# A two-pass decoder layer on eight cores: the first pass's input by token tile, its stages in other slots, and the second pass's end with other buffers

**Trace summary.** The page is one execution under the profiler, slowest core; times in us unless marked ns, Lnnn a source line. Parts: engine busy times, 40 slices in busy tenths (PEclk is TensorE's granted clock), DMA queues, the critical chain, the costliest instruction groups (busy, mean ns, idle before and its releaser), DMA issues.

```text
span 2361.5 us, 37295 instructions; the slowest of 8 cores (2332.0 to 2361.5 us)
## 1 busy us (share of the span) xinstructions
PE 2062.8 (87%) x14360; PEld 1374.7 (58%) x14360; DVE 932.7 (39%) x1599; ACT 657.0 (28%) x1196; POOL 112.1 (5%) x206
## 2 busy tenths in 40 slices
PE   0967895898999756999876899999999999999997
PEld 0555574666666544666542466666666666666664
DVE  3744535525455424753222233333333333333255
ACT  3446453455464412311111132200120012002221
POOL 1000000000000000000000000000000000000000
PEclk9988997999999887999987999999999999999999
DMA  9574785664433397537899735666666666666522
GB/s 227 101 141 109 159 161 103 119 119 81 77 68 63 90 190 206 78 66 130 139 157 167 138 72 103 144 121 137 130 141 130 139 125 131 134 134 125 109 74 97
DMA packets 72110, 291.40 MB, mean 123 GB/s; under 512 B 13294, under 2 KB 26734, under 8 KB 48514
## 3 DMA queue, kind: packets, MB, share of 16 engines
q0 software_dynamic: 34592, 191.56, 47.3%
q1 hardware_dynamic: 37346, 97.45, 14.6%
HBM read 449.61 MB, written 31.18 MB: 204 GB/s over the span
## 4 chain that ended last, share of the span: by engine, by line
PE 72%; DMA 14%; DVE 5%; ACT 5%; issue 3%; SPq 0%; DVEq 0%; ACTq 0%; POOLq 0%
PE ps L1033 19%; PE ps L1052 14%; PE ps L469 9%; PE ps L884 5%; PE ps L1019 5%; PE ps L1073 5%; PE ps L865 5%; DMA stg<-xT 4%; DMA o_mv<-ost 3%; PE ps L477 2%; DMA X<-xpT 2%; DMA hs<-cv 2%; DVE xc L1604 1%; DMA hs<-ck 1%; PE ps L531 1%
## 5 line engine op out<-in xcount | busy, mean ns | idle before, releaser
L1033 PE MATMUL ps<-hq,hs 128*128 128x347 bf16 (+1 forms) x3072 | 453.9, 311 | 0.0
L1033 PEld LDWEIGHTS ps<-hq,hs 128*128 128x128 bf16 x3072 | 300.3, 98 | 152.7
L469 PE MATMUL ps<-xn,hs 128*128 128x347 bf16 (+1 forms) x2256 | 357.8, 318 | 21.6 <-ACT xrb L1128 6.2
L1052 PE MATMUL ps<-hG,hs 128*128 128x347 bf16 (+1 forms) x2304 | 340.3, 311 | 0.0
L469 PEld LDWEIGHTS ps<-xn,hs 128*128 128x128 bf16 x2256 | 222.5, 100 | 140.1 <-issue 26.2
L1052 PEld LDWEIGHTS ps<-hG,hs 128*128 128x128 bf16 x2304 | 225.3, 98 | 114.6
L1512 ACT ACTIVATE hG<-tmp 128x347 bf16<-128x347 f32 (+1 forms) x192 | 94.5, 493 | 693.8 <-DVE tmp L2174 693.7
L2174 DVE SCALAR_TENSOR_TENSOR tmp<-ps,nsum 128x347 f32<-128x347 f32 (+1 forms) x192 | 99.5, 519 | 310.8 <-PE ps L1033 304.5
L2188 DVE TENSOR_TENSOR X<-X,ps 128x347 f32<-128x347 f32 x144 | 74.3, 516 | 227.8 <-PE ps L1052 227.8
L884 PE MATMUL ps<-hq,hs 128*128 128x347 bf16 (+1 forms) x768 | 118.8, 318 | 13.7 <-DMA hs<-w_cq 10.8
L477 PE MATMUL ps<-hs,xn 128*128 128x256 bf16 x1024 | 119.2, 277 | 6.6 <-ACT uc L1161 5.1
(11 more groups left out here) (376 smaller groups left out, 2121.5 us busy)
## 6 DMA issues: line engine op xcount, KB each, us to landing
hs<-w_in POOLq DMA_DIRECT2D x32, 1024.0 KB, 10.6
hs<-w_up POOLq DMA_DIRECT2D x32, 1024.0 KB, 10.6
hs<-w_down POOLq DMA_DIRECT2D x28, 1024.0 KB, 10.7
stg<-xT SPq DMA_DIRECT2D x32, 520.0 KB, 6.5
hs<-ck POOLq DMA_DIRECT2D x16, 1024.0 KB, 9.7
hs<-cv POOLq DMA_DIRECT2D x16, 1024.0 KB, 20.4
Ut<-s_C SPq DMA_DIRECT2D x32, 512.0 KB, 6.2
o_sC<-Ut SPq DMA_DIRECT2D x32, 512.0 KB, 8.4
```

Of the source, the lines that this page charges most:

```text
L469: t = e.matmul(PS[:, b, 0:n], slot[:, c, j * 128:(j + 1) * 128], xn_[:, c, t0:t0 + n], start=c == 0, stop=c == 15)
L1033: t = e.matmul(PS[:, b, 0:n], slot[:, c, j * 128:(j + 1) * 128], hq[:, c, t0:t0 + n], start=c == 0, stop=c == 15)
L1052: t = e.matmul(PS[:, b, 0:n], slot[:, c, j * 128:(j + 1) * 128], hG[:, c, t0:t0 + n], start=c == 0, stop=c == 15)
```

**Starting point.**

| | before |
|---|---|
| median of 3 runs | 2356.64 us |
| profiled execution, its own time | 2363.0 us |
| span of its slowest core | 2361.5 us |
| TensorE matmul busy | 2062.8 us (87%) |
| VectorE busy | 932.7 us (39%) |
| ScalarE busy | 657.0 us (28%) |
| chain that ended last | PE 72%, DMA 14%, DVE 5%, ACT 5%, issue 3% |
| matmul busy in 0 to 60 us | 6.33 us |
| matmul busy in 60 to 420 us | 283.14 us |
| matmul busy in 800 to 900 us | 49.25 us of 100 |
| DMA engines busy in 800 to 900 us | 0.82 |

**Task.**

```python
def mixer(h, ...):                    # h = rmsnorm(x, g_mix)
    z = h @ w_in                      # x_r, gate, u, v, o and the two mLSTM gates
    xc = causal_conv(x_r); hs = rglru(xc)
    uc = silu(causal_conv(u)); q, k = uc @ wq, uc @ wk
    hm, C, n, m = mlstm_chunkwise(q, k, v, ig, lf, C0, n0, m0)
    return concat([rmsnorm(hs * gelu(gate)), rmsnorm(hm) * sigmoid(o)]) @ w_out

def mem_kv(mem):
    mn = rmsnorm(mem, g_mem)
    return mn @ w_mk, mn @ w_mv       # both are outputs too

x = x + mixer(rmsnorm(x, g_mix))
x = x + cross_attn(rmsnorm(x, g_xattn), mk, mv)
x = x + square(relu(rmsnorm(x, g_ffn) @ w_up)) @ w_down
```

**Patch.** The front: x of the first half is packed by token tile and loaded in four parts per tile; squares, sum, factor and normalisation go tile by tile, and TensorE does the gates and the first x and u blocks of a tile as soon as that tile is there. Stages: none in group 0; the memory's and x's sums in group 1 and the start of 2, x's normalisation in the rest of 2 and in 3, through three staging buffers and two for squares, with the additions one slot behind. Keys: none behind group 0, then 2, 3 and 3. The samples' values are copied out of PSUM by ScalarE, not VectorE. The second pass's end: the memory times its gain comes back from a bf16 copy in DRAM that the first pass leaves, the eight value blocks have a buffer each, x's parts 1 to 3 are loaded at marks of the output projection, and the state C has a counter of its own for its store.

```diff
-for _k in range(4):
-    STAGE_AT[(0, 11 + _k)] = [_k]
-for _k in range(16):
-    STAGE_AT[(1, _k)] = [4 + _k]
-for _k in range(6):
-    STAGE_AT[(2, 4 + 2 * _k)] = [20 + _k]
-for _k in range(10):
-    STAGE_AT[(3, _k)] = [26 + _k]
+SUM_AT = {}
+for _k in range(20):
+    STAGE_AT[(1 + _k // 16, _k % 16)] = [_k]
+    SUM_AT[(1 + (_k + 1) // 16, (_k + 1) % 16)] = _k
+for _k in range(8):
+    STAGE_AT[(2, 8 + _k)] = [20 + _k]
+    STAGE_AT[(3, _k)] = [28 + _k]
+NSTG = 3
+GATES_AT = (None, 7, 5, 5)
+KEYS_OF = ((), (0, 1), (2, 3, 4), (5, 6, 7))
...
+            def first_tile(ti, slot):
+                t0, n = TM[ti]
+                b = take_in(accf, ("g", 0, ti), ACT, "g", 0, ti)
+                xb = [take_in(accf, ("x", 0, 0, j, ti), ACT, "x", 0, 0, j, ti) for j in range(2)]
+                for c in range(16):
+                    e.wait_ge(DVE.sem, DVE.at("xn", 0, c, ti))
+                    t = e.matmul(PS[0:36, b, 0:n], wgb[:, c, :], xn0[:, c, t0:t0 + n], start=c == 0, stop=c == 15)
...
+            first_sum(0)
+            slot_x, hi_x = h_in(("x", 0, 0))
+            first_tile(0, slot_x)
+            first_tile(1, slot_x)
+            slot_u, hi_u = h_in(("u", 0, 0))
+            first_u(0, slot_u)
+            first_sum(2)
+            first_u(1, slot_u)
+            first_tile(2, slot_x)
...
                     if s == 12:
-                        b = take_in(acc0, ("vs", u), DVE, "vs", u)
+                        b = take_in(acc0, ("vs", u), ACT, "vs", u)
...
-                if s == 13:
-                    e.wait_ge(PE.sem, PE.at("vs", u))
-                    e.tensor_copy(vS[:, 2 * u:2 * u + 2, :], PS[:, acc0.bank(("vs", u)), 0:32].rearrange("p (j t) -> p j t", j=2)).then_inc(DVE.sem, DVE.up("vs", u))
...
-                    e.wait_ge(in_mem2.sem, in_mem2.at())
-                    for c8 in range(2):
-                        e.tensor_tensor(mn2[:, c8 * 8:c8 * 8 + 8, :], memT2[:, c8 * 8:c8 * 8 + 8, :], prm[:, P_GMEM + c8 * 8:P_GMEM + c8 * 8 + 8].unsqueeze(2).to_broadcast([128, 8, 256]), ALU.mult).then_inc(DVE.sem, DVE.up())
-                    DVE.note("mn2")
...
             def mem_values(m):
                 e.wait_ge(PE.sem, PE.at("mv", m))
-                if m > 1:
-                    e.wait_ge(out_mem[m % 2].sem, out_mem[m % 2].at("mv", m - 2))
-                e.tensor_tensor(ost2[m % 2][:, :, :], PS[:, acc.bank(("mv", m)), :].rearrange("p (i n) -> p i n", i=2), mcol.unsqueeze(2).to_broadcast([128, 2, 256]), ALU.mult).then_inc(DVE.sem, DVE.up("mv", m))
+                e.tensor_tensor(ost2[m][:, :, :], PS[:, acc.bank(("mv", m)), :].rearrange("p (i n) -> p i n", i=2), mcol.unsqueeze(2).to_broadcast([128, 2, 256]), ALU.mult).then_inc(DVE.sem, DVE.up("mv", m))
...
-            for i in range(8):
-                e.dma_start(out=X[:, i * 2:i * 2 + 2, :], in_=xpT_d[:, i * 2:i * 2 + 2, :]).then_inc(in_x0[i].sem, in_x0[i].up(by=16))
+            for ti, (t0, n) in enumerate(TM):
+                for i in range(4):
+                    at = 16 * t0 + i * 4 * n
+                    e.dma_start(out=X0[ti][:, i * 4:i * 4 + 4, :], in_=xpT_d[:, at:at + 4 * n].rearrange("p (c n) -> p c n", c=4)).then_inc(in_x0[ti][i].sem, in_x0[ti][i].up(by=16))
...
-            e.dma_start(out=memT2[:, :, :], in_=mem_d).then_inc(in_mem2.sem, in_mem2.up(by=16))
+            e.wait_ge(out_mn.sem, out_mn.at())
+            e.wait_ge(DVE.sem, DVE.at("yl", 7))
+            e.dma_start(out=mn2[:, :, :], in_=mn_d).then_inc(in_mem2.sem, in_mem2.up(by=16))
...
-                if m == 3:
+                if m == 5:
                     e.wait_ge(PE.sem, PE.at("xn1 end"))
                     load_X(0)
...
+            e.wait_ge(out_mv.sem, out_mv.at("end"))
+            for i in range(1, 4):
+                e.wait_ge(PE.sem, PE.at("out", (0, 2, 5)[i - 1], 0, 0))
+                load_X(i)
```

More of the change, by code:

```diff
@@ L169, in build_program @@
         in_h = [tally("in_h%d" % i) for i in range(4)]
-        in_x0 = [tally("in_x0_%d" % i) for i in range(8)]
-        in_stg = [tally("in_stg%d" % i) for i in range(2)]
+        in_x0 = [[tally("in_x0_%d_%d" % (ti, i)) for i in range(4)] for ti in range(3)]
+        in_stg = [tally("in_stg%d" % i) for i in range(NSTG)]
         in_smp = tally("in_smp")
@@ L274, in build_program @@
         ost2 = [p.put("ost2", [2, 256], F32) for _ in range(2)]
-        memT2 = Plan(nc, R12 + 49920, R12 + 66560).put("memT2", [16, 256], F32)
+        p = Plan(nc, R12 + 49920, R12 + 66560)
+        ost2 += [p.put("ost2", [2, 256], F32) for _ in range(6)]
         off_c = R12 + 66560
@@ L314, in build_program @@
         stg = [p.put("stg", [NT], F32) for _ in range(2)]
[L315 to L318, removed]
+        stg.append(Plan(nc, off_sig, off_mrep).put("stg", [NT], F32))
+        p = Plan(nc, R12 + 13 * 2080, R12 + 33280)
+        sq3 = [gelf, p.put("sqg", [NT], F32)]
+        X0 = [Plan(nc, at, at + 22208).put("X0", [16, TM[ti][1]], F32) for ti, at in enumerate((off_w + 26368, R12, off_w + 4160))]
+        sqa = Plan(nc, R12 + 22208, off_w).put("sqa", [4, 347], F32)
+        sqb = Plan(nc, off_nd, off_e).put("sqb", [4, 347], F32)
+        XS = Plan(nc, off_ce - 5568, END).put("XS", [4, 347], F32)
         p = Plan(nc, off_nd, off_e)
@@ L391, in build_program @@
             plan_h(("v", 0, u), w_in_d[12 + u])
-            plan_h(("mk", u * 2), w_mk_d[u * 2])
-            plan_h(("mk", u * 2 + 1), w_mk_d[u * 2 + 1])
+            for m in KEYS_OF[u]:
+                plan_h(("mk", m), w_mk_d[m])
         plan_h(("ge", 0), w_in_d[4])
@@ L435, in build_program @@
         acc0 = Ring([0, 1, 2, 3, 4, 5], TK)
+        accf = Ring([0, 1, 2, 3, 4, 5, 6, 7], TK)
         acc = Ring([0, 1, 2], TK)
@@ L455, in take_in, with first_sum, norm_sum @@
                 return b
-            def norm_sum(q):
-                e.wait_ge(DVE.sem, DVE.at("XS", q))
-                src = XS if q == 0 else ssum
+            def first_sum(ti):
+                t0, n = TM[ti]
+                e.wait_ge(DVE.sem, DVE.at("XS", 0, ti))
+                b = take_in(accf, ("xr", 0, ti), ACT, "xr", 0, ti)
+                for r in range(4):
+                    t = e.matmul(PS[:, b, 0:n], onesf[:, :], XS[:, r, 0:n], start=r == 0, stop=r == 3)
+                t.then_inc(PE.sem, PE.up("xr", 0, ti))
+            def norm_sum():
+                e.wait_ge(DVE.sem, DVE.at("XS", 1))
                 for ti, (t0, n) in enumerate(TM):
-                    b = take_in(acc0, ("xr", q, ti), ACT, "xr", q, ti)
-                    e.matmul(PS[:, b, 0:n], onesf[:, :], src[:, t0:t0 + n], start=True, stop=True).then_inc(PE.sem, PE.up("xr", q, ti))
+                    b = take_in(acc0, ("xr", 1, ti), ACT, "xr", 1, ti)
+                    e.matmul(PS[:, b, 0:n], onesf[:, :], ssum[:, t0:t0 + n], start=True, stop=True).then_inc(PE.sem, PE.up("xr", 1, ti))
             def columns(ring, name, key, slot, xn_, j, ti, of, *mark):
@@ L556, in pass0_slot @@
             def pass0_slot(u, s):
-                if s == 5:
+                if s == GATES_AT[u]:
                     lru_gates(acc0, 0, 2 * u)
-                if s in (12, 13):
+                if s in (12, 13) and u > 0:
                     conv_u(acc0, 0, u, s - 12)
-                if s == 13:
+                if (u, s) == (0, 12):
+                    turn_uc(acc0, 0, 0, 0)
+                    turn_uc(acc0, 0, 0, 1)
+                    turn_rows(acc0, 0)
+                if s == 13 and u > 0 or (u, s) == (0, 15):
                     lru_gates(acc0, 0, 2 * u + 1)
@@ L586, in tensor_program @@
                     if c == 15:
                         t.then_inc(PE.sem, PE.up("g", 0, ti))
[L588 to L591, removed]
+                    for j in range(2):
+                        t = e.matmul(PS[:, xb[j], 0:n], slot[:, c, j * 128:(j + 1) * 128], xn0[:, c, t0:t0 + n], start=c == 0, stop=c == 15)
+                        if c == 15:
+                            t.then_inc(PE.sem, PE.up("x", 0, 0, j, ti))
@@ new lines, in first_tile, with first_u @@
+                    if (ti, c) == (0, 13):
+                        first_sum(1)
+            def first_u(ti, slot):
+                for j in range(2):
+                    columns(accf, "u", (0, 0, j, ti), slot, xn0, j, ti, ACT, "u", 0, 0, j, ti)
+            first_sum(0)
[6 more added lines that the diff above has]
+            first_u(1, slot_u)
@@ L592, in tensor_program @@
+            first_tile(2, slot_x)
+            PE.note("h", hi_x)
+            first_u(2, slot_u)
+            PE.note("h", hi_u)
+            conv_u(acc0, 0, 0, 0)
+            conv_u(acc0, 0, 0, 1)
+            lru_gates(acc0, 0, 0)
             for u in range(4):
[L593 to L596, removed]
+                if u > 0:
+                    slot, hi = h_in(("x", 0, u))
+                    for s in range(6):
+                        j, ti = divmod(s, 3)
@@ L597, in tensor_program @@
                         columns(acc0, "x", (0, u, j, ti), slot, xn0, j, ti, ACT, "x", 0, u, j, ti)
```

(160 more changed lines are left out.)

102 lines of the change are left out of this document (52 added, 50 removed).

**Predicted.** The prediction took chains of waits, not TensorE's work, to bound the kernel where the change acts. Gains of 27, 30 and 50 us sum to 107, less about 7 given back: 2257 us, range 2215 to 2300.

**Effect.**

| | before | after |
|---|---|---|
| median | 2356.05 us | 2322.6 us |
| profiled execution, its own time | 2363.0 us | 2322.6 us |
| span of its slowest core | 2361.5 us (core 0) | 2321.1 us (core 2) |
| matmul busy | 2062.8 us | 2072.6 us |
| first matmul | 50.41 us | 28.36 us |

A forecast was written before the change was run, and what follows sets the result against it.

The forecast's parts named there:

- keep their order and shift earlier: Parts behind the second pass's end: claimed to run in the same order, only sooner; no size of its own.
- The front: Start of first pass: x loaded by token tile, matmuls near 30 us, u's columns done about 78; 27 us off.
- The rest of the first pass: First pass behind u's first columns: waits for samples' values and u's copy go, some moves to stages; 30 us off.
- The second pass's end: Chain of memory reload and three value stores: no store waited for, reload brings half the bytes; 50 of 72 us.
- Given back later: Deduction from the sum of the three gains: about 7 us lost where the transfers bunch up.
- The adverse case: First pass waits some 60 us more for transfers and squares, moved x loads delay the output projection: 2325 us.
- 36 stages in 35 slots: First pass, within the strongest way to end not faster: stages outnumber slots, some 60 us more waiting.

**Why the prediction was wrong.**

The direction was right and the size was not: 107 us were counted, 100 with 7 taken off, and 33 came. The 33 us are the second pass's end: with its old end put back and the changed first pass kept, the kernel took 2358.95 us beside 2364.92 for the kernel before, and 2322.6 with the new end.

**The main cause: the first pass's gain stops at the pass boundary.** This is the largest single loss, 24.4 us on the slowest core; three terms that were counted too large, by 17, 16 and 12 us, make the rest. The step that failed is that the later parts would "keep their order and shift earlier". The prediction added 27 us for the front and 30 us for the rest of the first pass as if whatever TensorE gains there moved the second pass. On the slowest core TensorE did end the first pass 24.4 us earlier (369.9 instead of 394.3 us), but ScalarE's first copy of the second pass came at 402.64 us, where it had come at 402.66. That copy writes over the tile of the normalised memory and waits for stores. Two of them stood in a row: the third key block of the last group waits 12.5 us for one of two buffers, so the last keys' store is issued at 380.7 us, and behind it the change puts its own new store of the memory, which ends near 402.5. TensorE sat idle 24.7 us. The other cores show the same: on the mean of the eight TensorE ended the first pass 14.0 us earlier and began the second pass's x columns 6.0 us later. With the memory's store issued in group 1 the kernel took 2320.01 us, 2.6 less; with the keys' wait also moved from ScalarE to VectorE, 2307.15 us, 15.5 less, and TensorE's wait at the boundary was 3.3 us. The changed first pass alone, with the old end of the second pass, measured 0.9972 of the time before (0.9947 to 0.9998): next to nothing. The prediction did not name this wait. The kernel before already held it, hidden: its last keys' store, 7.12 us from 395.40, ended at the moment at which TensorE was through, and TensorE waited 0.34 us.

The Trainium skill, "DMA: Bandwidth & Descriptors", section "Rules for kernel authors", advises to issue a transfer early and to wait for its semaphore late. The runs agree, most of all as to the wait: moving the wait bought 12.9 us, moving the issue 2.6.

**The front: 27 us counted, 10 came.** The prediction expected u's first columns done at 78 us, from the landing of the third tile. They ended at 95.3, against 105.35 before (11.7 us earlier on the mean of the eight cores). The start itself was forecast well: near 30 us, and 28.36 measured. The step that failed is that the third tile's chain was taken as the end of the front. TensorE was: the granted clock, busy times and counts by stretch (of the kernel before from 50.40, of the changed one from 28.36) show it.

```profile
50.40:105.35 54.95, 48.49 (x265) 24.91 (x266) 39.77 (x35) 23.37 (x44) 1.10 (x2) 0.97 0.59 98
```
```profile
28.36:95.29 66.93, 58.64 (x265) 25.25 (x266) 36.42 (x57) 21.18 (x41) 6.80 (x10) 0.92 0.78 155
```

TensorE (the first pair after the length) is busy 58.64 us of 66.93, so with a start at 28.36 us it could not have ended before 87.0. The other 8.3 us are waits for VectorE's normalised chunks. It had been busy 48.49 us. Of the 10.2 us more, 5.7 are the f32 sums, four matmuls for each tile instead of one: 4.49, 2.50 and 2.50 us after, 3.80 in all before. The rest comes with a lower granted clock (the third number from the end), 0.92 instead of 0.97, over a stretch in which TensorE waits six times for those chunks. A matmul of 347 columns in f32 took 0.62 us, a quarter of the 2.50, against 0.147 us for one in bf16 in the same front (32 in 4.71 us). The Trainium skill, "FP8 and Floating Point Precision", section "TensorE Precision Notes", has four passes for true f32, and the rows agree.

**The rest of the first pass: 30 us counted, 14 came on TensorE.** That is from the slowest core of one kernel to that of the other; on the mean of the eight cores it is 2 us (14.0 less 11.7). The waits for the samples' values and for u's copy, 32.9 and 8.7 us, went as foreseen. The prediction said that packed stages would take some of it back, and gave that no number. On the slowest core 27 us of the 41.6 came back: the wait for the memory's sum grew by 6.7 us (8.2 to 14.9) and that for x's sum by 4.1 (7.2 to 11.3), and new waits of 10.1 us for VectorE's copies of x and 6.3 us for ScalarE came. A load of x's stage took 25.11 us in the chain. Group 2 took 86.3 us where it had taken 72.4, group 3 70.3 instead of 84.3, so these two cancel. With both sums asked for some slots later, on top of the memory's early store and the keys' wait on VectorE, the kernel took 2294.56 and 2297.67 us instead of 2307.15; the two waits were on the path once the boundary was open. What part of group 2's growth is its third key block (3.5 us by its matmuls) and what part the stages' transfers was not tried apart.

**The second pass's end: 50 us counted, 38.4 came.** The mechanism was right: the three value stores of 18.29, 20.21 and 23.05 us left the chain, and the first residual came at 879.65 us instead of 918.07. The 72 us that the prediction cut down to 50 were not the whole chain, though: behind the value stores the residual waited 17.74 us for the store of the state C, and the change took that off as well. What each of the two is worth was not tried apart. The term was too large because the stretch then ran into the transfers themselves (length, busy times by engine, then granted clock, DMA share and GB/s, before and after):

```profile
802.00:918.10 116.10, 58.24 (x417) 44.69 (x414) 30.37 (x53) 17.25 (x43) 4.76 (x9) 0.76 0.84 201
```
```profile
807.90:879.70 71.80, 48.93 (x406) 39.94 (x406) 25.70 (x50) 16.44 (x40) 4.61 (x9) 0.92 0.99 195
```

The DMA engines' mean busy share is 0.99, where it was 0.84, though they move no more bytes in a microsecond. x's part 0 took 40.5 us to land, and TensorE waited 9.5 us for the residual behind it. With that load issued four value blocks earlier the wait turned into 5.3 us for the output projection's weights, and the kernel took 2321.36 us. So most of the wait moved from one transfer to another. Its profiled execution began the second pass 4.5 us later than the changed kernel's, and from there to the last residual it was some 4 us shorter, so whether the order of the loads is worth a few us stays open.

**Given back later: 7 us counted.** Of the 38.4 us at 880 us the medians show 33. The spans of the two profiled executions differ by 40.4, so no loss behind this point is shown.

**The adverse case** that the prediction named (a first pass 60 us longer) did not come. That its time, 2325 us, was within 3 us of the measured one is luck. Its "36 stages in 35 slots" was a miscount too, as the change gives each of the 36 stages a slot.

**What to carry to other kernels.**

Before the savings of a stage are added to those of the next, look at what the next stage's first instruction waits for, on every engine, and not only at what bound it last: a wait that just fits today is the bound once the stage ahead is shorter. A store that leaves a tile which the next phase overwrites belongs right behind the tile's completion, and its wait on the engine that overwrites it; here the place of the wait was worth 12.9 us and that of the store 2.6. When two profiles are compared, look at all cores: before, the eight cores ended the first pass between 362.8 and 394.3 us, after between 363.4 and 371.9, so the two slowest cores show a larger gain than the mean. And an estimate of a start that comes earlier needs a second bound beside it, the engine's own work from that start on.

**What the runs showed of the hardware.**

How long a store takes to land is not told by its size, nor by how busy the DMA engines are. The keys' store of 256 KB took 7.12 us at 395.40 in the kernel before, with a DMA share of 1.24 and 198 GB/s while it ran (the profile's share can exceed 1), and 15.14 us at 364.73 in the changed kernel, with a share of 1.02 and 166 GB/s. The store of half the memory, 512 KB in the profile's count, took 19.91 us at 1.09 and 221 GB/s. Over its eight keys' stores the slowest core showed 7.1 to 16.6 us before and 11.9 to 26.8 us after. What sets it was not tried. The 2.1 MB load of x's part 0 took 40.53 us at 838.95 beside the value blocks' weights; the shortest of the four parts took 12.5 us.
